# Six modulation tiles moved forward among the pooling's products, and the first expert's up weights loaded without waiting for the token stores

**Trace summary.** How to read it: one execution, slowest core, us unless ns; L and a number is a source line. 1 busy time by engine, 2 the same in 40 slices (tenths; PEclk the granted TensorE clock), 3 DMA queues, 4 the chain that set the end, 5 groups by cost and what they waited for, 6 DMA issues and landing times.

```text
span 2154.6 us, 29452 instructions
## 1 busy us (share of the span) xinstructions
PE 2063.0 (96%) x12296; PEld 1599.8 (74%) x12296; DVE 1283.0 (60%) x1857; ACT 1008.8 (47%) x1449; POOL 225.3 (10%) x146
## 2 busy tenths in 40 slices
PE   7989989899989998999999999999999999999998
PEld 5666757655566675888788888889877778888887
DVE  4568768866647774266647666435245566766633
ACT  3546644344436663478745333324244455433322
POOL 0012212266412210000000000000000000000000
PEclk9989999999999998999999999999999999999999
DMA  9989980132257983211212222222223122323220
GB/s 405 361 347 376 384 320 16 44 130 106 113 196 285 356 349 129 110 40 40 79 70 103 102 96 100 112 89 96 78 101 101 50 89 79 118 78 118 78 108 39
DMA packets 39014, 322.65 MB, mean 150 GB/s; under 512 B 7471, under 2 KB 7599, under 8 KB 20015
## 3 DMA queue, kind: packets, MB, share of 16 engines
q1 hardware_dynamic: 26216, 287.54, 35.2%
q0 software_dynamic: 11200, 27.80, 3.7%
q10 hardware_dynamic: 1456, 5.32, 0.6%
HBM read 309.02 MB, written 24.19 MB: 155 GB/s over the span
## 4 chain that ended last, share of the span: by engine, by line
PE 85%; DVE 7%; ACT 3%; DMA 2%; issue 2%; POOL 0%; SPq 0%; ACTq 0%; DVEq 0%; POOLq 0%
PE PS L167 81%; DVE work L2616 2%; DMA ring<-in_wmod 1%; PE PS L807 1%; PE PS L1447 1%; PE PS L1218 0%; POOL sq L3047 0%; ACT XH L1582 0%; DVE sq L2628 0%; DMA ring<-in_wexp 0%; DVE work L2794 0%; PE PS L933 0%; DVE work L2864 0%; PE PS L949 0%; ACT work L1951 0%
## 5 line engine op out<-in xcount | busy, mean ns | idle before, releaser
L167 PE MATMUL PS<-HS,RS 128*128 128x512 f32 (+1 forms) x3224 | 729.0, 385 | 0.2 <-DVE XL L2693 0.2
L167 PEld LDWEIGHTS PS<-HS,RS 128*128 128x128 f32 x3224 | 594.8, 188 | 123.3 <-issue 2.6
L2131 DVE TENSOR_TENSOR RS<-ring,RS 128x1024 fp32r<-128x1024 f32 x199 | 243.7, 1227 | 306.5 <-ACT RS L1540 306.5
L1540 ACT ACTIVATE RS<-ring 128x1024 fp32r<-128x1024 f32 x199 | 208.0, 1051 | 258.5 <-PE PS L167 258.5
L167 PE MATMUL PS<-RS,HS 128*128 128x512 f32 x1344 | 308.0, 390 | 3.1 <-DVE HS L2495 2.7
L167 PEld LDWEIGHTS PS<-RS,HS 128*128 128x128 f32 x1344 | 251.5, 188 | 56.2 <-issue 2.2
L2062 ACT ACTIVATE work<-work,vec 128x512 f32<-128x512 f32 x88 | 71.8, 816 | 240.0 <-DVE work L2932 240.0
L2131 DVE TENSOR_TENSOR CR<-ring,WR 128x1024 fp32r<-128x1024 f32 x128 | 153.3, 1222 | 36.0 <-ACT WR L1540 33.8
L1540 ACT ACTIVATE WR<-ring 128x1024 fp32r<-128x1024 f32 x140 | 146.7, 1057 | 47.3 <-PE PS L167 43.1
L167 PE MATMUL PS<-WR 128*128 128x512 f32 (+1 forms) x384 | 136.1, 404 | 0.0
L167 PE MATMUL PS<-work 128*64 128x128 f32 (+6 forms) x1152 | 126.8, 354 | 4.9 <-ACT work L1540 1.5
(11 more groups left out here) (318 smaller groups left out, 2897.2 us busy)
## 6 DMA issues: line engine op xcount, KB each, us to landing
ring<-in_wexp SPq DMA_DIRECT2D x32, 2048.0 KB, 10.5
ring<-in_wmod SPq DMA_DIRECT2D x23, 2048.0 KB, 10.9
ring<-in_ffnu SPq DMA_DIRECT2D x22, 2048.0 KB, 8.1
ring<-in_wexp SPq DMA_DIRECT2D x32, 1024.0 KB, 10.9
ring<-in_ffnd SPq DMA_DIRECT2D x10, 2048.0 KB, 7.3
ring<-in_dilqk SPq DMA_DIRECT2D x5, 2048.0 KB, 8.1
ring<-in_sbqk SPq DMA_DIRECT2D x4, 2048.0 KB, 8.1
ring<-in_dilv SPq DMA_DIRECT2D x3, 2048.0 KB, 8.0
```

The costliest lines, as they stand in the source:

```text
L167: return T.matmul(out, l, r, start=start, stop=stop, skip_group_check=True)
L1540: return S.activation(out, x, ACT.Copy, **kw)
L2131: V.tensor_tensor(lo, src, hi.bitcast(F32), ALU.subtract).then_inc(w_lo, 1)
```

**Timings so far.**

| | us |
|---|---|
| time, median of 3 | 2154.85 |
| profiled execution, its own time | 2155.9 |
| its span in the profile | 2154.6 |
| TensorE busy | 2063.0 (96%) |
| VectorE busy | 1283.0 (60%) |
| ScalarE busy | 1008.8 (47%) |
| GpSimd busy | 225.3 (10%) |
| TensorE busy from 40 to 60 us, and from 60 to 84 us | 18.80, 23.13 |
| TensorE busy from 114 to 126 us, and from 126 to 132 us | 8.28, 4.05 |
| DMA engines' busy share from 96 to 114 us / 114 to 126 us | 0.96 / 0.70 |

**Task.**

```python
def modulate(x, g, shift, scale):
    return rmsnorm(x, g) * (1.0 + scale) + shift

# first_block, layer 0 (c: condition of the tokens, c_ctx: of the context)
sh1, sc1, g1, sh2, sc2, g2 = adaln(c, w_mod[i], b_mod[i])      # silu(c) @ w_mod + b_mod, cut in 6
a_lat = modulate(x, norm1_g[i], sh1, sc1)
y_lat = pool_mixer(a_lat, pool_w[j], pool_b[j], pool_ls[j])     # windowed means, 4 products of 256x256
x = x + g1 * y_lat
x = x + g2 * hier_moe(modulate(x, norm2_g[i], sh2, sc2), ...)   # router, 2 of 16 experts for each token
# the same for the context s with c_ctx
```

**Patch.** Tiles 4 to 9 take other places in TensorE's program: the rows of 5 to 8 now stand among the pooling's products, those of 9 behind the first stream's spread and ahead of the second stream's sums. ScalarE's copies and VectorE's bias additions follow the new order; VectorE does tiles 6 to 8 inside the addition to X, and ScalarE copies tile 9 between the first stream's root and the second stream's squares. In SyncE's program the wait for the six token stores ahead of the first expert's up weights is gone; what is left ahead of them is the queue's order and the free buffer (the rows of tile 12).

```diff
--- before.py
+++ after.py
@@ -690,34 +690,38 @@
             rows(3)
             cols(2)
             cols(3)
-            for i in range(4):
-                product(i)
+            product(0)
+            product(1)
             rows(4)
+            product(2)
+            product(3)
+            cols(4)
+            rows(5)
             product(4)
             product(5)
-            cols(4)
+            cols(5)
+            rows(6)
             product(6)
             product(7)
-            rows(5)
+            cols(6)
             product(8)
             product(9)
-            cols(5)
-            for i in range(10, 16):
+            rows(7)
+            for i in range(10, 13):
                 product(i)
-            rows(6)
+            cols(7)
+            rows(8)
+            for i in range(13, 16):
+                product(i)
+            cols(8)
             for c in range(8):
                 stat_add(2, c)
-            rows(7)
-            cols(6)
             pe.wait_ge(md_b, 16)
             stat_spread(2)
+            rows(9)
             for c in range(8):
                 stat_add(3, c)
-            cols(7)
-            rows(8)
             stat_spread(3)
-            cols(8)
-            rows(9)
             cols(9)
             rows(10)
 
@@ -1619,20 +1623,19 @@
             ada(3, 7)
             for i in range(12):
                 product(i)
-                if i in (3, 7):
-                    ada(4 + i // 4, 6 + i // 4)
+                if i in (1, 3, 5, 9):
+                    ada((4, 5, 6, 7)[(1, 3, 5, 9).index(i)], 6 + (i // 2 % 2 if i < 9 else 1))
             for c in range(8):
                 square(2, c, XL[:, c, :], pl_x, 8 + c + 1)
                 if c < 4:
                     product(12 + c)
-            ada(6, 6)
+                if c == 1:
+                    ada(8, 6)
             root(2)
-            ada(7, 7)
+            ada(9, 7)
             for c in range(8):
                 square(3, c, XC[:, c, :], pl_x, 16 + c + 1)
             root(3)
-            for n in (8, 9):
-                ada(n, 6 + n % 2)
 
         def route(layer, nt):
             HD = A["tokens"]
@@ -2221,6 +2224,9 @@
             def add(s):
                 X = (XL, XC)[s]
                 for c in range(8):
+                    if 8 * s + c in (6, 10, 13):
+                        U = {6: 6, 10: 7, 13: 8}[8 * s + c]
+                        ada(U, 6 + U % 2)
                     dve.wait_ge(md_b, 8 * s + c + 1)
                     V.scalar_tensor_tensor(out=X[:, c, :], in0=mixed[s][:, c, :], scalar=plv[:, c, s:s + 1], in1=X[:, c, :],
                                            op0=ALU.mult, op1=ALU.add).then_inc(pl_x, 1)
@@ -3160,7 +3163,6 @@
         for n in range(16):
             load("wmod", n)
         load("wdn", 0)
-        sp.wait_ge(ht_out, 96)
         load("wup", 0)
         sp.wait_ge(xg[0], 16)
         load("wup", 1)
```

**Effect.** The kernel needs nearly the same time, 0.40% more.

The changed kernel takes 2164.11 us (median of 8 executions, 2158.43 to 2166.22) against 2154.96 us before (8 executions, 2152.04 to 2156.84): ratio 1.0040, 95% interval 1.0028 to 1.0053, so 9 us slower, between 6 and 11 us. The range of the prediction ended at 2157.5 us.

A forecast was written before the change was run, and what follows sets the result against it. Two successive chains, to the router's logits and to the first expert, bound the kernel to about 300 us, then TensorE; 4 us lost and 6 regained, carried almost one for one, gave 2153 us, 8 in 10 between 2149 and 2157.5.

The forecast's parts named there:

- The series behind tile 9: Norm ahead of the router: second stream's squares, root and reciprocal fall in series with the scaling, which starts 4 us later, at 88.
- The two waits for root and reciprocal: Norm ahead of the router: about 1.6 us of root and reciprocal become idle, another about 1.4 us come in series.
- the regain of 6 us: Start of first expert: weights loaded beside token stores, gather at 121, landed near 126, rows turned and split by 130.
- The gather's own time: First expert's gather: with the queues to itself it takes near the 4.3 us minimum, against 8.7 us before.
- The counter-case: Token stores: 2 MB of weights delay the last ones 5 us, first products start 3 us later, time 2158 us; no chance given.
- the outcome within 0.2% of before: Whole kernel: changed time within 0.2% of before, given 0.65; faster by over 0.2% had 0.20, slower 0.15.

**Why the prediction was wrong.**

The main cause of the loss is the place of tile 9 in TensorE's program. With its rows behind the first stream's spread, the second stream's sums could not start before them, and root, reciprocal and spread of both streams and tile 9 itself came one after another, uncovered: the scaling ahead of the router began 45.75 instead of 41.52 us after the first pooling product. With tile 9's rows and columns ahead of the two spreads and its copy behind the squares, and all the rest of the change kept, the scaling began after 41.75 us and the kernel took 2156.19 us, ratio to before 1.0000 (0.9985 to 1.0014), where the change as made has 1.0040 (1.0028 to 1.0053). By the traces the first mixture then ended 6.9 us earlier than in the changed kernel: 4.0 us are this series, 0.4 us an earlier first pooling product, and 2.5 us a faster landing of the second expert's weights (8.6 instead of 11.1 us), whose cause is not shown.

Point by point:

- The series behind tile 9 was foreseen, and its size came out: 4 us forecast, 4.23 us measured. The size is in part luck, since the terms named for it (three more rows of 2.0 us ahead of the last pooling product, 1.6 us of idle root and reciprocal, 2.6 us of squares, 1.4 us of a second root and reciprocal, less two rows) add up to 7.6 us, not 4. In the traces the three rows and the turns with them made the way from the first to the last pooling product 6.36 us longer, and the way from there to the scaling 2.13 us shorter: three rows had left it, not two, and of the squares only 0.70 us was idle time, because TensorE's sums followed them one by one. The two waits for root and reciprocal were right (1.57 and 1.44 us). The forecast put ScalarE's early copy and TensorE's late rows together; the runs part them. With only the copy put back 1.2 us came back, with only TensorE's order put back 4.0 us.
- The step that failed is the regain of 6 us: gather at 121, landed near 126, first products by 130. It kept the last token store at its old 4.57 us, though the 2 MB of weights were now to travel beside it. The store took 8.29 us, and 9.85 us with the wait removed alone. The gather's own time was right (4.33 us, forecast near 4.3), but it started at 126.66 instead of 121: 3.7 us of that by the store, 1.9 us because the scaling was 5.9 instead of 4 us later. The first products began at 135.37 instead of 130. By the Trainium skill's page "DMA: Bandwidth & Descriptors", section "Queues, rings and completion order", each DMA engine serves the queues that it has work for in turn, a packet of each; the trace agrees in so far as a store that shares the engines with the weights takes about twice as long (8.1 to 9.9 us against 3.7 to 4.6).
- A second price was left out of the sum: the second expert's weights are issued only when the first gather has landed. They landed at 142.1 us, and since expert 0's activation stands behind their high halves in ScalarE's program, TensorE stood idle for 6.1 us, 1.8 us at that place before. So the removed wait moved the gap from expert 0 to expert 1: beside a kernel with the new order and the wait kept, the first products began 3.4 us earlier (135.37 against 138.73), and the instruction behind the gap only 0.5 us earlier (147.31 against 147.83). By itself, in the old order, it gave 2157.35 against 2156.12 us, ratio 1.0002 (0.9987 to 1.0018), and the experts ended 1.2 us earlier. The forecast had it worth 6 us.
- The counter-case was the right mechanism: weights hold up the last stores by 5 us (3.7 measured), first products 3 us later (3.2 measured). Its 2158 us lay above the range's end of 2157.5 us, yet inside the outcome within 0.2% of before (up to 2159.2 us); only 0.15 was given to anything slower than that, which is what came. The 2158 us left out the second expert's wait and whatever lies behind the experts.
- The sum to the end of the experts is, by the two traces, 1.70 us ahead of the first pooling product, 4.23 us of series, and 0.27 us between the scaling and the last scatter, 6.20 in all; the removed wait gave nothing on top of the late routing in this kernel. That lies at the lower end of the 6 to 11 us measured. The new order alone cost 4.4 us in the median (ratio 1.0021, 1.0005 to 1.0036), with the experts 6.5 us late in its trace.
- What stays open: the changed kernel's profile is 3.4 us longer also behind the experts, in code that the change does not touch. In eight profiles that part lasted from 1848.9 to 1856.5 us, the changed one's being the longest, and a plain delay of 5.5 us in the kernel before moved the median by 5.7 us. So those 3 us are not shown to belong to the change. With the new order alone the last scatter came just as late (307.97 us) and the median was 3.6 us lower; the intervals of the two ratios overlap. What does go with the time is TensorE's mean granted clock: in the 31 executions of the kernel before it was 0.985 in the fastest (2151.40 us) and 0.978 in the slowest (2166.43 us), and in the changed kernel it was 0.987 in the fastest (2158.43 us) and 0.981 in the slowest (2166.22 us).

**What to carry to other kernels.**

Work that fills TensorE while a root and a reciprocal are made elsewhere is worth its place, not its time: before moving it forward, ask what will then stand between the sums and the spread, and keep one piece for each such gap. Freeing a transfer early pays only if the transfers that it now meets, and the next one that is still held, have slack; price a store that shares the engines at twice its time, as measured here, and look at the second user of the buffers as well as the first. A shift of a microsecond or two at the start of a chain was passed on whole to the scaling here and is smaller than the noise, so it is read from the interval between two events of the trace and not from the end, which here spread over 15 us in one and the same kernel.

**What the runs showed of the hardware that was not expected.**

In all five kernels with the new order the rows of modulation tile 3 ran at half clock for a while, in none of the three with the old order, although up to there TensorE's program is the same. Timeline of the changed kernel, 0 to 46 us, and then of the kernel before:

```profile
38.62 3.61 PE L167 MATMUL PS<-ring,sc 128*32 128x128 f32 x64 [3.09 <-DMA ring<-in_wmod]
```

```profile
38.58 1.96 PE L167 MATMUL PS<-ring,sc 128*32 128x128 f32 x64 [2.99 <-DMA ring<-in_wmod]
```

In both kernels TensorE had stood idle for about 3 us for the same weight tile; in one it came back at 1.2 GHz (3.61 us; 2.88 to 3.61 in the five; granted clock 0.58 from 38 to 42 us), in the other at 2.4 GHz (1.96 us; up to 2.05 in the three; granted clock 1.00). The first pooling product is 1.0 to 1.8 us later for it. Why it goes with the order is not known, and there is one trace of each kernel; the earlier differences seen are, in all five, a gap of 0.2 to 0.5 us among the first transposes of the tokens, where TensorE waits for their load, and in four of the five another of 0.2 to 0.3 us at 21 us; none of the three with the old order has either. The Trainium skill's page "TensorE: Matmul & The Clock Gate", section "Part 1: The HAM clock gate", says that the number of slow products at a kernel's start varies from run to run in one and the same kernel, with the phase of the gate. That the same holds where TensorE comes back from a wait, as here, is not shown: no run shows the phase.

A store of 512 KB that landed in 3.7 to 4.6 us with the weights held back took 8.1 to 9.9 us in the five kernels in which they travelled beside it, while the first gather, 8.5 to 9.2 us with the weights beside it, fell to between 4.2 and 4.4 us: the same bytes at another place in the chain.
